# Moving the row scaling of the RMS norms to VectorE with a deeper pipeline, and reordering the key, query and value work of the window layer

**Trace summary.** How to read it: one execution, slowest core, us unless ns; L and a number is a source line. 1 busy time by engine, 2 the same in 40 slices (tenths; PEclk the granted TensorE clock), 3 DMA queues, 4 the chain that set the end, 5 groups by cost and what they waited for, 6 DMA issues and landing times.

```text
span 2894.7 us, 42932 instructions
## 1 busy us (share of the span) xinstructions
PE 2719.4 (94%) x16064; PEld 2468.8 (85%) x16064; DVE 1554.7 (54%) x2698; ACT 811.8 (28%) x1438; POOL 853.9 (29%) x522
## 2 busy tenths in 40 slices
PE   5789999999799999999998888898899999999998
PEld 5678888988699999999996778777689999999997
DVE  4234444344536666666664243454536666666665
ACT  4331212112522222222216342444452222222220
POOL 5003322332343334333324100000143333443330
PEclk8889999999899999999998899898899999999999
DMA  4121011101121111111110221101011111112111
GB/s 144 51 59 45 23 52 46 41 20 38 39 72 44 43 43 51 51 43 43 43 52 23 66 81 30 23 12 51 25 50 44 43 43 43 43 54 56 49 30 60
DMA packets 186037, 135.50 MB, mean 47 GB/s; under 512 B 19616, under 2 KB 175456, under 8 KB 185888
## 3 DMA queue, kind: packets, MB, share of 16 engines
q1 hardware_dynamic: 181760, 129.69, 16.2%
q10 hardware_dynamic: 4160, 4.19, 0.5%
HBM read 124.61 MB, written 11.27 MB: 47 GB/s over the span
## 4 chain that ended last, share of the span: by engine, by line
PE 80%; PEld 8%; ACT 4%; DVE 3%; issue 2%; POOL 1%; PEldq 1%; DMA 0%; SPq 0%; ACTq 0%; DVEq 0%
PE ps L1690 45%; PE ps L1748 13%; PE ps L1727 8%; PEld ps L1690 4%; PE ps L1909 2%; PEld ps L2043 2%; POOL w_lo L634 1%; PE ps L1894 1%; PE ps L1883 1%; ACT normed L658 1%; PEld ps L1716 1%; ACT prob L757 1%; ACT w_hi L630 1%; PEldq L1707 1%; PE ps L1741 1%
## 5 line engine op out<-in xcount | busy, mean ns | idle before, releaser
L1173 DVE TENSOR_TENSOR x<-x,ps 128x512 f32<-128x512 f32 (+1 forms) x1086 | 705.7, 683 | 444.8 <-PE ps L1748 371.1
L1690 PE MATMUL ps<-hT_hi,w_hi 128*128 128x352 f32 x2976 | 679.9, 331 | 20.0 <-POOL w_lo L634 19.7
L634 POOL TENSOR_TENSOR w_lo<-w_raw,w_hi 128x1024 fp32r<-128x1024 f32 x150 | 366.3, 2461 | 1052.9 <-ACT w_hi L630 879.9
L1690 PE MATMUL ps<-hT_lo,w_hi 128*128 128x352 f32 x2976 | 672.2, 327 | 0.0
L1690 PE MATMUL ps<-hT_hi,w_lo 128*128 128x352 f32 x2976 | 667.5, 327 | 0.0
L1690 PEld LDWEIGHTS ps<-hT_hi,w_lo 128*128 128x128 f32 x2976 | 532.8, 190 | 57.7 <-issue 0.7
L1690 PEld LDWEIGHTS ps<-hT_hi,w_hi 128*128 128x128 f32 x2976 | 515.0, 192 | 23.8 <-issue 13.0
L1690 PEld LDWEIGHTS ps<-hT_lo,w_hi 128*128 128x128 f32 x2976 | 516.0, 191 | 3.5 <-issue 2.0
L1748 PE MATMUL ps<-w_pair_hi,m_hi_lo 128*128 128x512 f32 x1120 | 350.0, 394 | 0.0
L1098 POOL TENSOR_TENSOR w_pair_lo<-w_pair_sum,w_pair_hi 128x512 fp32r<-128x512 f32 x100 | 128.6, 1294 | 435.3 <-ACT w_pair_hi L658 435.3
L1727 PE MATMUL ps<-w_hi,m_hi_lo 128*128 128x512 f32 (+1 forms) x688 | 232.1, 419 | 19.2 <-POOL w_lo L634 8.6
(11 more groups left out here) (252 smaller groups left out, 3075.0 us busy)
## 6 DMA issues: line engine op xcount, KB each, us to landing
w_raw<-in_w_ffn_in_dram SPq DMA_DIRECT2D x176, 256.0 KB, 3.2
w_pair_raw<-in_w_ffn_out_dram SPq DMA_DIRECT2D x88, 256.0 KB, 4.4
w_raw<-in_w_in_hgrn_dram SPq DMA_DIRECT2D x52, 256.0 KB, 4.7
w_raw<-in_w_out_dram SPq DMA_DIRECT2D x32, 256.0 KB, 3.9
w_raw<-in_w_in_swa_dram SPq DMA_DIRECT2D x24, 256.0 KB, 3.9
x<-in_x_prompt_dram SPq DMA_DIRECT2D x8, 512.0 KB, 9.5
w_raw<-in_w_mem_kv_dram SPq DMA_DIRECT2D x16, 256.0 KB, 6.1
cache<-in_cache_mem_k_dram SPq DMA_DIRECT2D x4, 1024.0 KB, 7.0
```

Of the source, the lines that this page charges most:

```text
L634: nc.gpsimd.tensor_tensor(slot(1, s), raw[:, z, :], slot(0, s).bitcast(F32), ALU.subtract).then_inc(w_lo, 1)
L1173: return V_.tensor_tensor(out, a, b, op)
L1690: return mmul(ps[:, b0 + g, 0:TW], slot(a, s)[:, P * k:P * k + P], hT[b][:, k, TW * g:TW * g + TW], start=m < 3, stop=m >= 69)
```

**Starting point.**

| | before |
|---|---|
| time, median of 3 (us) | 2894.61 |
| lowest and highest (us) | 2884.97, 2896.55 |
| profiled execution, its own time (us) | 2896.55 |
| profiled execution, span (us) | 2894.7 |
| TensorE matmul busy | 2719.4 us, 94% |
| TensorE weight load busy | 2468.8 us, 85% |
| VectorE busy | 1554.7 us, 54% |
| ScalarE busy | 811.8 us, 28% |
| GpSimd busy | 853.9 us, 29% |
| mean granted TensorE clock | 0.959 |
| TensorE matmul in the chain that ended last | 80% |

**Task.**

```python
def rmsnorm(x, g):
    xf = x.astype(F32)
    y = xf * lax.rsqrt(jnp.mean(xf * xf, axis=-1, keepdims=True) + EPS) * g.astype(F32)
    return y.astype(x.dtype)
...
def layer(x, i, mk, mv, hg_s0, buf_k, buf_v):
    h = rmsnorm(x, norm_mix[i])
    ...
        p = h @ w_in_swa[j]
        q = head_rms(p[..., :nq].reshape(B, L, SW_Q_HEADS, SW_HEAD_DIM), swa_q_norm[j])
        k = head_rms(p[..., nq:nq + nk].reshape(B, L, SW_KV_HEADS, SW_HEAD_DIM), swa_k_norm[j])
        v = p[..., nq + nk:nq + 2 * nk].reshape(B, L, SW_KV_HEADS, SW_HEAD_DIM).astype(F32)
    ...
    x = x + jnp.concatenate([tok.astype(dt), mo.astype(dt)], axis=-1) @ w_out[i]
    gu = rmsnorm(x, norm_ffn[i]) @ w_ffn_in[i]
    g, u = jnp.split(gu, 2, axis=-1)
    x = x + (jax.nn.silu(g) * u) @ w_ffn_out[i]
```

**Change tried.** In all four norms the row scaling is now done by VectorE, one tile behind the statistics, and the reciprocal moves with it: VectorE adds to tile i, then scales tile i - 1, then applies the gain to tile i - 3. The gain and the high part thus come three tiles behind instead of two. In the window layer TensorE runs the first query projection whole before the key sums, the sums of the first queries come before the second projection, and the value projection comes ahead of the sums of the second queries and of the transposes of the last keys, which use another PSUM bank (6 instead of 3). The order on ScalarE and VectorE follows.

```diff
-        nV, nX = Steps(sem("norm_rstd_vec"), ["rstd"]), Steps(sem("norm_rows"), ["xn"])
-        nG = Steps(sem("norm_gain_vec"), ["g0", "g1"])
+        nV, nG = Steps(sem("norm_rows_vec"), ["rstd", "xn"]), Steps(sem("norm_gain_vec"), ["g0", "g1"])
...
-        kT, kV = Steps(sem("window_pe"), ["rows", "v"]), Steps(sem("window_vec"), ["pad", "rows", "v"])
+        kT, kV = Steps(sem("window_pe"), ["v", "rows"]), Steps(sem("window_vec"), ["pad", "v", "rows"])
...
-            def norm_rows(r, src, m):
-                wait(act, nV, r, "rstd")
-                A(xn[0:m, r % 2, :], src[0:m], ACT.Copy, nX, r, "xn", scale=nrstd[0:m, r:r + 1])
...
-                for i in range(len(srcs) + 2):
+                for i in range(len(srcs) + 3):
...
-                    if i >= 2:
-                        _, m, dst, c0 = srcs[i - 2]
-                        norm_hi(r0 + i - 2, dst, c0, m)
-                    if i < len(srcs) and first is not None:
-                        src, m, dst, c0 = srcs[i]
-                        norm_rows(r0 + i, src, m)
+                    if i >= 3:
+                        src, m, dst, c0 = srcs[i - 3]
+                        norm_hi(r0 + i - 3, dst, c0, m)
...
                     query_std(U_Q, 0)
+                    head_squares(U_Q + 1, B_F)
                     pump.upto(J_V + 2)
-                    head_squares(U_Q + 1, B_F)
                     query_std(U_Q + 1, B_F)
...
-                    if i >= 2:
-                        r, (_, m, g) = r0 + i - 2, srcs[i - 2]
+                    if 1 <= i <= len(srcs):
+                        r, (src, m, _) = r0 + i - 1, srcs[i - 1]
+                        wait(dve, nA, r, "std")
+                        V_.reciprocal(nrstd[0:m, r:r + 1], nstat[0:m, r:r + 1]).then_inc(nV.sem, 1)
+                        wait(dve, nV, r, "rstd")
+                        V_.tensor_scalar(xn[0:m, r % 2, :], src[0:m], nrstd[0:m, r:r + 1], None,
+                                         ALU.mult).then_inc(nV.sem, 1)
+                    if i >= 3:
+                        r, (_, m, g) = r0 + i - 3, srcs[i - 3]
                         wait(dve, nT, r, "tr")
...
-                    if i < len(srcs):
-                        r, (_, m, _) = r0 + i, srcs[i]
-                        wait(dve, nA, r, "std")
-                        V_.reciprocal(nrstd[0:m, r:r + 1], nstat[0:m, r:r + 1]).then_inc(nV.sem, 1)
-                        if o is None:
-                            wait(dve, nV, r, "rstd")
-                            V_.tensor_scalar(xn[0:m, r % 2, :], srcs[i][0][0:m], nrstd[0:m, r:r + 1], None,
-                                             ALU.mult).then_inc(nX.sem, 1)
...
                     head_gain(U_Q, 0, qh[:, 0, :], col(S_GQ))
-                    dve.wait_ge(stored, 16 * (NS0 + 2))
-                    wait(dve, kT, 0, "rows")
-                    V_.tensor_copy(ktok[:, 0, :], ps[:, 3, 0:256])
-                    V_.tensor_copy(ktok[0:TS, 1, :], ps[0:TS, 3, 256:512]).then_inc(kV.sem, 1)
                     query_norm(U_Q)
                     head_gain(U_Q + 1, B_F, qh[:, 1, :], col(S_GQ))
-                    query_norm(U_Q + 1)
-                    wait(dve, qN, U_Q + 1, "n")
                     wait(dve, kT, 0, "v")
                     V_.tensor_copy(vwin[:, 0:8, :], ps[:, 0:4, :].rearrange("p b (i c) -> p (b i) c", i=2))
                     V_.tensor_copy(vwin[0:TS, 8, :], ps[0:TS, 4, 0:256]).then_inc(kV.sem, 1)
+                    query_norm(U_Q + 1)
+                    wait(dve, qN, U_Q + 1, "n")
+                    dve.wait_ge(stored, 16 * (NS0 + 2))
+                    wait(dve, kT, 0, "rows")
+                    V_.tensor_copy(ktok[:, 0, :], ps[:, 6, 0:256])
+                    V_.tensor_copy(ktok[0:TS, 1, :], ps[0:TS, 6, 256:512]).then_inc(kV.sem, 1)
...
+                    feat(J, 0, 0, qP)
                     key_sums(U_KEYS + 1)
-                    feat(J, 0, 0, qP)
+                    query_sums(U_Q, 0)
                     wait(pe, qD, U_KEYS + 1, "std")
-                    feat(J + 1, 1, B_F, qP, (0, 2))
-                    wait(pe, qN, U_KEYS + 1, "n")
-                    for h in range(2):
-                        nc.tensor.transpose(ps[:, 3, P * h:P * h + P], kpad[:, h, SEQ:SEQ + P], ident)
-                        ins = nc.tensor.transpose(ps[0:TS, 3, 256 + P * h:256 + P * h + P],
-                                                  kpad[:, h, WIN + SEQ:WIN + T], ident)
-                    ins.then_inc(kT.sem, 1)
-                    query_sums(U_Q, 0)
-                    feat(J + 1, 1, B_F, qP, (1, 2))
+                    feat(J + 1, 1, B_F, qP)
                     J += 2
-                    query_sums(U_Q + 1, B_F)
                     wait(pe, qD, U_Q, "std")
-                    wait(pe, kV, 0, "rows")
                     both_cols(J, hT, [(i, rows(i)) for i in range(NT)],
                               lambda i, m: ps[0:m, i // 2, 256 * (i % 2):256 * (i % 2) + 256])
                     pe.drain().then_inc(kT.sem, 1)
+                    query_sums(U_Q + 1, B_F)
+                    wait(pe, qN, U_KEYS + 1, "n")
+                    for h in range(2):
+                        nc.tensor.transpose(ps[:, 6, P * h:P * h + P], kpad[:, h, SEQ:SEQ + P], ident)
+                        ins = nc.tensor.transpose(ps[0:TS, 6, 256 + P * h:256 + P * h + P],
+                                                  kpad[:, h, WIN + SEQ:WIN + T], ident)
+                    ins.then_inc(kT.sem, 1)
-                    wait(pe, kV, 0, "v")
+                    wait(pe, kV, 0, "rows")
                     wait(pe, qN, U_Q + 1, "n")
```

More of the change, by code:

```diff
@@ L559, in _ @@
                 else:
-                    wait(sp, kV, 0, "v")
+                    wait(sp, kV, 0, "rows")
                     store(new_swk_p[0, 0].rearrange("w h d -> w (h d)"), ktok[:, 0, :])
@@ L1784, in transposes @@
             def transposes(r, m):
-                wait(pe, nX, r, "xn")
+                wait(pe, nV, r, "xn")
                 if r >= 2:
```

**Outcome.** The edit cost 1.4% of the run time.

| | before | after |
|---|---|---|
| time, median (us) | 2894.55 | 2936.59 |
| lowest and highest (us) | 2884.97, 2896.55 | 2926.11, 2937.34 |
| profiled execution, span (us) | 2894.7 | 2924.6 |
| VectorE busy (us) | 1554.7 | 1602.3 |
| ScalarE busy (us) | 811.8 | 784.0 |

The changed kernel is slower: ratio 1.0143, 95% interval 1.0111 to 1.0175, which is 42 us between the medians. The two profiled executions are 30 us apart: that of the changed kernel took 2926 us at a mean granted clock of 0.958, as did one of its timed runs, while the three others took 2936 to 2937 us at 0.951 to 0.953. TensorE did the same work in both, so the loss is idle time and clock.

What follows compares the result with a forecast made beforehand. TensorE was taken as the bound, busy 94% of the span and carrying 80% of the chain that ended last. The reordered stretch at +12 us and the norms at +8 made about +20 us, 2915 us, range 2899 to 2928.

Steps and rivals of the forecast that it cites:

- the price of a norm tile with the scaling on VectorE: Norms: VectorE becomes the limit at 3.4 to 4.1 us a tile against ScalarE's 3.35; all norms +8 us.
- the median of 1.39 us: Norms: the scaling's time on VectorE with GpSimd at work, taken as the upper price of 0.75 to 1.4 us.
- The deeper pipeline: Norms: with the gain three tiles behind, each norm ends about 1 us later.
- The first norm: First norm, whose scaling was already on VectorE: stays about even.
- The mixer norm of layer 1: Layer 1: the 0 to +0.7 us a tile from VectorE's limit is mostly hidden here.
- The reordered stretch: Layer 1, around the value projection: +10.5 - 3.6 + 4.8, less small waits, plus about 1.5 at the tail: +12 us.
- a bare key norm: Layer 1, ahead of the first query sums: key norm, root and gain leave TensorE idle about 10.5 us.
- the wait that goes: Layer 1, ahead of the second query sums: TensorE's wait of 3.63 us disappears.
- the late weight split: Layer 1: squares come ahead of the weight split, so the value projection waits about 4.8 us.
- The rival of the forecast: Norms are chains: deeper pipeline saves 1 us a tile over 27 tiles, stretch costs 10; about 2878 us; chance of faster 0.12.

**Why the prediction had the direction right and the size wrong.**

The kernel became 42 us slower (1.0143, interval 1.0111 to 1.0175). The forecast was slower by 20 us, at 2915 us, and at most 2928; the time was 2936.6. Two causes make up the loss, each near half: the change of the norms alone gave ratio 1.0065 (2914 us), and the reordering of the window layer alone 1.0067 (2913 us). In the norms VectorE's scaling waits out GpSimd's subtraction in five of the nine tiles of each feed-forward norm (2.5 to 2.8 us instead of 0.76); in the window layer TensorE waits 10.6 us for a key norm that ran under matmuls before.

**The main cause in the norms, and the step that failed.** The step that failed is the price of a norm tile with the scaling on VectorE: the forecast took the scaling at 0.75 to 1.4 us, a tile at 3.4 to 4.1 us (its own parts add up to 3.5 to 4.2) and all norms at +8 us. Measured in the changed kernel: in layer 0 the scaling took 2.64 to 2.68 us, a tile 5.3 us instead of 3.35, and the two feed-forward norms 7.6 and 7.2 us more, 14.8 together. The scaling does not run slowly beside GpSimd: it stands still until GpSimd's subtraction (2.38 us) is over, and ends 0.55 us behind it. All 17 scalings of the changed kernel that took over 1 us ended 0.54 to 0.57 us after the end of a GpSimd instruction, wherever in it they had begun. With the gain put ahead of the scaling, and nothing else changed, the scaling took 0.76 us for most tiles, a tile 3.4 us, and the kernel 23 us less. In the traces three norms took 21 us less (9.1, 4.8 and 7.2), and the whole span 13.5, as other stretches took more in that trace and the changed kernel's is of its faster runs. So it was not the amount of work on VectorE, which stayed the same, but that the scaling was issued just behind the start of GpSimd's instruction instead of near its end. The loop then holds itself in that place: the next gain waits behind the scaling, the high part on the gain, and GpSimd on the high part, so each subtraction begins just as the next scaling comes up.

The trace of the kernel before showed this already, in its first norm. VectorE's timeline:

```profile
14.51 0.75 DVE L1225 TENSOR_SCALAR normed<-x,norm_rstd 128x1024 f32<-128x1024 f32 x1
...
51.08 1.16 DVE L1225 TENSOR_SCALAR normed<-x,norm_rstd 128x1024 f32<-128x1024 f32 x1
```

and GpSimd's:

```profile
49.07 2.61 POOL L1078 TENSOR_TENSOR hT_lo<-normed_gained,hT_hi 128x1024 fp32r<-128x1024 f32 x1 [0.20 <-ACT hT_hi L658]
```

The scaling at 14.51 ran with GpSimd idle. The one at 51.08 ended at 52.24, which is 0.56 us after GpSimd's end at 51.68: the same tail as above, and the six scalings over 1 us in this norm all end that far behind a subtraction or weight split of GpSimd (0.54 to 0.56). So the median of 1.39 us, which the forecast read as a rate under load, was a wait cut short because those scalings came late in a GpSimd instruction. A spread of 0.75 to 1.90 us on equal shapes was the hint. The Trainium skill says this on the page "SBUF — State Buffer", section "Who interferes with whom": a VectorE `tensor_scalar` from SBUF to SBUF in a two-port mode and a GpSimd instruction contend for one pair of ports, and "Whoever issues first gets the shared pair for the whole instruction; the other **fully blocks** (not throttle)". The traces agree on a scaling that comes second, with 2.68 us behind GpSimd's start and 0.76 where none of the subtraction, or only its last 0.2 us, lay ahead.

**The deeper pipeline.** The forecast said about 1 us later at the end of each norm. With the scaling back on ScalarE and the depth kept, the two feed-forward norms took 3.6 and 0.7 us more than before; with VectorE scaling after the gain, 1.5 us less and the same. So the depth cost 3.6 us at most, in one norm of one variant. The first norm stayed even, as forecast. The mixer norm of layer 1 did too (92.39 us before, 91.72 after), but not because the scaling was hidden there: with the gain ahead of the scaling it took 86.89 us, so the held scaling cost 4.8 us there, of the 5.5 that the new norm gave without it. (Of these 5.5 us 5.2 are busy time of TensorE, at a granted clock of 0.94 instead of 0.87.) The even result was luck.

**The reordered stretch.** The forecast was a bare key norm, 10.5 us of idle TensorE, less 3.6 for the wait that goes, plus 4.8 for the late weight split, in all 12. Measured: 10.63, 3.63 and 4.65 us, and 13.2 for the whole stretch (68.7 to 81.9). This step was right to about 1 us, and its largest part is shown: putting the key sums back ahead of the projection cut the wait to 2.58 us and the stretch by 6.9. What it left out is the clock. TensorE's idle time in the stretch grew by 10.7 us (7.7 to 18.4), and its busy time by 2.5 (60.97 to 63.51) for the same 408 matmuls, as the granted clock was 0.85 instead of 0.93: behind the long idle three matmuls of the second query projection took 0.88 us at first and 0.48 once the clock was back.

**What the sum left out.** Stretches that the change does not touch take different times from run to run, with the granted clock: the attention of layer 1 took 312.4 us at 0.89 in the kernel before and 300.8 at 0.93 in a variant with the same instructions there. In the changed kernel and with the reordering alone it took 316.4 at 0.87, 4 us over before, 3.8 of them busy time of TensorE. The five traces of kernels with the window layer reordered (one of them but for the key sums) lie at 313.2 to 316.4 us and the three with the old order at 300.8 to 312.4, so the reordering may carry part of it into the attention; how much is open, with one trace of each variant. So is where the 11 us between the changed kernel's 2926 us and its 2937 us lie: their mean clocks differ (0.958, and 0.951 to 0.953), but only a run of the first kind was profiled. A range of about 15 us up and down was narrow for a kernel whose own runs spread by 23 (2881 to 2905 us in 25 runs).

**The rival of the forecast.** It held that the norms were chains in which the deeper pipeline would hide the statistics and save 1 us a tile. In the changed kernel the first tiles of the feed-forward norm did come 2.2 us apart, while GpSimd had no subtraction to do yet; from its first subtraction on they came 5.3 apart. With both causes removed the kernel took 0.9984 of before (0.9971 to 0.9997): about 0.2%, with an interval that almost reaches none, is what the new norms gave in the better order.

**What to carry to other kernels.**

Before a copy or a scaling from SBUF to SBUF moves to VectorE, look at what GpSimd does at that point of the loop: here an instruction of 0.76 us became one of 2.68, with no idle time shown, and the order in which VectorE issues its work decides it. When rows of equal shape spread by a factor of two (0.75 to 1.90 us here), lay them beside the other engines' timelines and compare the ends before taking the median as a price. And when a reduction with a long VectorE step behind it (here a reciprocal of 6.75 us) is moved behind the matmuls that hid it, that step stands bare on TensorE's path, and here the matmuls after the idle ran at the lower clock at first.

**What the runs showed of the hardware.**

- The scaling (128 x 1024, float32, SBUF to SBUF) took 0.75 to 0.76 us with GpSimd idle and 2.68 us when it began 0.25 us behind the start of GpSimd's subtraction, ending 0.55 us after it; begun 0.2 us before the subtraction's end it took 0.76. The add (beside it in part) and the gain, with one operand in PSUM, took 1.40 and 1.27 us, as alone.
- The same attention instructions took 300.8 to 316.4 us in eight traces, at granted clocks of 0.93 to 0.87; the scatter of the whole kernel (2881 to 2905 us for the kernel before) goes with the mean clock, 0.970 at 2881.53 us and 0.956 at 2904.56 us.
